# One hybrid decoder step on one core: the weighted values of a cache group placed between the score passes of the next

### What does this kernel compute?

```python
def fox_sample(k_past, v_past, logf_past, q, k, v, logf):      # 8 sequences, 12 heads of 64
    lp = logf_past
    suffix = (cumsum(lp, axis=1, reverse=True) - lp).transpose(0, 2, 1)
    g = cumsum(logf, axis=1).transpose(0, 2, 1)
    s_past = einsum('bqhd,bkhd->bhqk', q, k_past) * scale + g[..., :, None] + suffix[..., None, :]
    s_new = einsum('bqhd,bkhd->bhqk', q, k) * scale + g[..., :, None] - g[..., None, :]
    p = softmax(concatenate([s_past, where(causal, s_new, -inf)], axis=-1))
    return einsum(p[..., :n_past], v_past) + einsum(p[..., n_past:], v)

def fox_prompt(q, k, v, logf):                                   # 512 tokens, 12 heads, blocks of 128 queries
    sc = einsum('bqhd,bkhd->bhqk', qb, k) * scale + cb[..., :, None] - cum[..., None, :]
    return einsum('bhqk,bkhd->bqhd', softmax(where(causal, sc, -inf)), v)
```

### Which lines change?

On TensorE, a group's score passes are taken apart. Pass 0 is followed by the first prompt step of the group, then comes pass 1, and ahead of each of the passes 2 to 5 stand two value pages of the group before, all eight in all. The bias is added in 4 products of 128 columns instead of 16 of 32. The second prompt step follows, then the turning of the probabilities and the weighting of a finished head. Pass 0 now waits for the copy of the last group's probabilities, where it waited for the exponential. ScalarE and VectorE order their own work to match; the turning of the key pages is split around the prompt's maxima and divisors, with the last two pages behind the divisors of the second prompt step.

```diff
 def prompt_step(n):
-    if n >= NT + 1 and (n - 1) % NT == 0 and n <= NSTEP + 1:
-        weigh((n - 1) // NT - 1)
...
-def score_group(g):
+def score_part(g, n):
     b = g // GS
-    pe.wait_ge(sem("k_turned"), GP * (g + 1))
+    if n == 0:
+        pe.wait_ge(sem("k_turned"), GP * (g + 1))
+        pe.wait_ge(sem("queries_staged"), b + 1)
+        if g:
+            pe.wait_ge(sem("probs_in"), g)
+        pe.wait_ge(sem("outputs_placed"), max(g - 1, 0) // GS)
+    for c in range(CG):
+        for q in range(4):
+            r = slice(32 * q, 32 * q + 32)
+            mm(ps[32 * c:32 * c + 32, 4 + q, 0:256], qcur[r, b % 2, c, n // 2, n % 2, :],
+               group_keys(q, g, 2 * HC * c + n), start=(n == 0), stop=False, skip_group_check=True)
+
+def add_bias(g):
     pe.wait_ge(sem("bias_turned"), g + 1)
-    pe.wait_ge(sem("queries_staged"), b + 1)
-    if g:
-        pe.wait_ge(sem("exp_done"), g)
-    pe.wait_ge(sem("outputs_placed"), max(g - 1, 0) // GS)
-    for n in range(2 * HC + 1):
-        for c in range(CG):
-            for q in range(4):
-                r = slice(32 * q, 32 * q + 32)
-                if n < 2 * HC:
-                    w = qcur[r, b % 2, c, n // 2, n % 2, :]
-                    x = group_keys(q, g, 2 * HC * c + n)
-                else:
-                    w, x = head_row[r, 32 * c:32 * c + 32], bias_T[r, g % 2, :]
-                last = mm(ps[32 * c:32 * c + 32, 4 + q, 0:256], w, x, start=(n == 0), stop=(n == 2 * HC))
+    for q in range(4):
+        r = slice(32 * q, 32 * q + 32)
+        last = mm(ps[:, 4 + q, 0:256], head_row[r, :], bias_T[r, g % 2, :], start=False, stop=True,
+                  skip_group_check=True)
     last.then_inc(sem("scored"), 1)
...
 def turn_out(b):
     pe.wait_ge(sem("out_scaled"), b + 1)
+    pe.wait_ge(sem("probs_in"), min(GS * (b + 1) + 1, NG))
...
 for g in range(NG):                          # TensorE
-    score_group(g)
+    score_part(g, 0)
+    prompt_step(2 * g)
+    score_part(g, 1)
+    for n in range(2, 2 * HC):
+        if g:
+            weigh_page(g - 1, 2 * (n - 2))
+            weigh_page(g - 1, 2 * (n - 2) + 1)
+        score_part(g, n)
+    add_bias(g)
     if g % GS == GS - 2 and new < NB:
         turn_new(new)
-    if g:
-        for p in range(GP // 2, GP):
-            weigh_page(g - 1, p)
+    prompt_step(2 * g + 1)
     if g % GS == GS - 2 and new < NB:
         weigh_new(new)
-    prompt_step(2 * g)
     turn_probs(g)
-    for p in range(GP // 2):
-        weigh_page(g, p)
+    if g % 2 == 0 and 2 <= g <= 2 * H:
+        weigh(g // 2 - 1)
     if g % GS == GS - 3 and new < NB:
         score_new(new)
     if g % GS == 0 and b:
         turn_out(b - 1)
-    prompt_step(2 * g + 1)
-for p in range(GP // 2, GP):
+for p in range(GP):
     weigh_page(NG - 1, p)
...
 for g in range(NG):                          # ScalarE
     if 1 <= 2 * g - 1 < NSTEP:
-        exp_prompt(2 * g - 1)
-    if 0 <= 2 * g - 2 < NSTEP:
-        take_turned(2 * g - 2)
-    exp_group(g)
-    if 1 <= 2 * g - 1 < NSTEP:
         take_turned(2 * g - 1)
-    take_probs(g)
     if 2 * g < NSTEP:
         exp_prompt(2 * g)
+    exp_group(g)
+    if 2 * g < NSTEP:
+        take_turned(2 * g)
+    take_probs(g)
+    if 2 * g + 1 < NSTEP:
+        exp_prompt(2 * g + 1)
...
 for g in range(NG):                          # VectorE
-    turn_pages(g + 1, range(0, 3))
-    if 1 <= 2 * g - 1 < NSTEP:
-        divisors(2 * g - 1)
+    turn_pages(g + 1, range(0, 1))
+    if 2 * g < NSTEP:
+        maximum(2 * g)
+    turn_pages(g + 1, range(1, 3))
+    if 2 * g < NSTEP:
+        divisors(2 * g)
     shift_group(g)
...
-    if 2 * g < NSTEP:
-        maximum(2 * g)
+    turn_pages(g + 1, range(3, 4))
+    if 2 * g + 1 < NSTEP:
+        maximum(2 * g + 1)
+    if g + 1 < NG:
+        turn_bias(g + 1)
     if g % 2 == 1 and g >= 3 and g // 2 - 1 < H:
         head_out(g // 2 - 1)
-    turn_pages(g + 1, range(3, 4))
-    if g + 1 < NG:
-        turn_bias(g + 1)
-    turn_pages(g + 1, range(4, 5))
-    if 2 * g < NSTEP:
-        divisors(2 * g)
-    turn_pages(g + 1, range(5, 8))
+    turn_pages(g + 1, range(4, 6))
+    if 2 * g + 1 < NSTEP:
+        divisors(2 * g + 1)
+    turn_pages(g + 1, range(6, 8))
...
-    if 2 * g + 1 < NSTEP:
-        maximum(2 * g + 1)
```

### Where does the old version spend its time?

One profiled execution on the slowest core, in us unless ns is written; L12 is line 12 of the kernel. 1 busy time (PEld: TensorE's weight loads), 2 busy tenths in 40 slices (PEclk: granted clock), 3 DMA queues, 4 the chain that ended last, 5 costly groups with the idle time before them and its releaser, 6 DMA issues.

```text
span 2256.5 us, 41057 instructions
## 1 busy us (share of the span) xinstructions
PE 2010.6 (89%) x16827; PEld 1490.6 (66%) x16827; DVE 1052.1 (47%) x1915; ACT 344.1 (15%) x796; POOL 196.5 (9%) x260
## 2 busy tenths in 40 slices
PE   6999587787778666989999999999997899999996
PEld 3777355555555443767777777677775677777774
DVE  4441556666566554453334444223455533344443
ACT  2002122122212111012221000111011022210002
POOL 1400000000000000200001222000001000002220
PEclk9999789999999977999999999999898999999998
DMA  4210688888889898122222222312111122222221
GB/s 164 75 38 4 249 308 318 312 308 314 307 312 328 295 351 335 67 75 75 75 75 75 75 75 75 112 39 75 46 36 64 58 75 75 75 75 75 75 75 42
DMA packets 127606, 320.40 MB, mean 142 GB/s; under 512 B 9852, under 2 KB 10130, under 8 KB 127294
## 3 DMA queue, kind: packets, MB, share of 16 engines
q1 hardware_dynamic: 123874, 304.65, 37.2%
q0 software_dynamic: 3296, 12.98, 1.6%
q10 hardware_dynamic: 252, 0.16, 0.0%
HBM read 309.20 MB, written 8.55 MB: 141 GB/s over the span
## 4 chain that ended last, share of the span: by engine, by line
PE 86%; issue 4%; DVE 4%; DMA 2%; ACT 2%; SPq 1%; ACTq 0%; POOL 0%; DVEq 0%
PE ps L837 50%; PE ps L1023 7%; PE ps L1045 4%; PE ps L1140 3%; PE ps L1141 3%; PE ps L969 2%; PE ps L968 2%; PE ps L980 2%; PE ps L752 1%; PE ps L753 1%; ACT wring L1445 1%; PE ps L781 1%; PE ps L1032 1%; PE ps L992 1%; PE ps L782 1%
## 5 line engine op out<-in xcount | busy, mean ns | idle before, releaser
L837 PE MATMUL ps<-work 128*128 128x288 f32 x1152 | 294.8, 409 | 12.0 <-DVE work L1640 7.8
L837 PE MATMUL ps<-xn,wring 128*128 128x288 f32 x1008 | 268.9, 410 | 16.7 <-DVE xn L1593 15.7
L837 PEld LDWEIGHTS ps<-work 128*128 128x128 f32 x1152 | 220.6, 192 | 74.7 <-issue 13.4
L837 PE MATMUL ps<-big,wring 128*128 128x288 f32 x944 | 252.9, 412 | 7.6 <-DVE big L2141 7.6
L1857 DVE STREAM_TRANSPOSE work<-work 128x768 f32<-128x768 f32 x256 | 238.2, 957 | 39.2 <-DMA work<-in_cache_k 38.5
L837 PEld LDWEIGHTS ps<-xn,wring 128*128 128x128 f32 x1008 | 193.4, 192 | 71.8 <-issue 16.5
L837 PEld LDWEIGHTS ps<-big,wring 128*128 128x128 f32 x944 | 182.2, 194 | 59.4 <-DVE big L2141 8.5
L1023 PE MATMUL ps<-work,big 32*32 32x256 f32 x6144 | 149.1, 414 | 59.5 <-issue 43.4
L1667 DVE TENSOR_TENSOR work<-ps,work 128x288 f32<-128x288 f32 x72 | 33.0, 458 | 321.1 <-PE ps L837 321.1
L685 POOL TENSOR_TENSOR h<-h,xn 128x288 f32<-128x288 f32 x96 | 106.1, 1108 | 812.5 <-DVE xn L1674 697.7
L1045 PE MATMUL ps<-wring 128*32 128x192 f32 x2048 | 123.6, 384 | 48.1 <-ACT wring L1445 34.5
(11 more groups left out here) (346 smaller groups left out, 2458.1 us busy)
## 6 DMA issues: line engine op xcount, KB each, us to landing
work<-in_cache_k SPq DMA_DIRECT2D x256, 384.0 KB, 5.7
wring<-in_cache_v SPq DMA_DIRECT2D x256, 384.0 KB, 7.9
wring<-in_w_up SPq DMA_DIRECT2D x16, 2048.0 KB, 8.2
wring<-in_w_down SPq DMA_DIRECT2D x16, 2048.0 KB, 7.8
wring<-in_w_in_odd SPq DMA_DIRECT2D x6, 2048.0 KB, 8.1
wring<-in_w_in_even SPq DMA_DIRECT2D x5, 2048.0 KB, 9.0
big<-in_w_out_even SPq DMA_DIRECT2D x2, 2048.0 KB, 16.7
wring<-in_w_out_odd SPq DMA_DIRECT2D x2, 2048.0 KB, 8.6
```

The lines of the kernel that those rows point to most:

```text
L837: last = mm(bank, w[:, k, :], x[:, k, :], start=k == 0 and not onto, stop=k == 3, skip_group_check=onto)
```

### What were the times without the change?

| what | value |
|---|---|
| time, median of 3 runs | 2256.04 us (2252.41 to 2258.34) |
| the profiled execution's own time | 2258.42 us |
| its span in the trace | 2256.5 us |
| TensorE (PE) busy | 2010.6 us, 89% |
| VectorE (DVE) busy | 1052.1 us, 47% |
| ScalarE (ACT) busy | 344.1 us, 15% |
| key pages, value pages loaded | 256 and 256, 384 KB each |
| score products, L1023 | 149.1 us busy, 59.5 us idle before them, 43.4 of it "issue" |
| value products, L1045 | 123.6 us busy, 48.1 us idle before them, 34.5 of it behind ACT L1445 |

### Did it help?

Run time went up by 4.2%.

The changed kernel takes 2349.66 us (median of 4 runs, 2348.14 to 2352.7) against 2255.31 us of the kernel before, run beside it: a ratio of 1.042 with a 95% interval of 1.0401 to 1.0439. It is 94 us slower, outside the predicted range. Its profiled execution has a span of 2350.7 us.

The account below looks back on a forecast made before the run. TensorE was taken to bound the prompt groups, DMA close behind: 19.2 us a group against 18.6, so 24 x 0.6 = 14 us more, less a little where DMA sets the pace, giving 2268 us, range 2234 to 2298 us.

Parts of the forecast that it names:

- 12 us more: Whole kernel: 2268 us predicted, from 14 us more over 24 prompt groups, less a little where DMA sets the pace.
- the sum: One prompt group after the change: 8.6 + 4.5 + 0.75 + 2.9 + 2.15 + 0.3 = 19.2 us against 18.6.
- the bias: On TensorE, after the score passes of a prompt group: adding the bias was put at 0.75 us, at the same rate.
- the rest of the pause: In the score burst on TensorE: about 0.3 us expected to remain of a 2.5 us pause that no wait explains.
- the new wait: TensorE, last score to next group's first: estimated 8.6 us, with about 4.5 us of work left there while keys are turned.
- The pause in the scores: TensorE's score burst: value pages between passes lower the issue rate, so the pause falls from about 2.5 to 0.3 us.
- The group of 18.6 us: One prompt group before the change, from score start to score start, with TensorE setting the pace; base for the 24 groups.
- The last seven groups: Groups at the kernel's end: expected to stay near 17.3 us each, the time of 16 key or value pages by DMA.

### Why was the prediction wrong in size?

**The main cause.** The prediction forecast 12 us more; 94 us more were measured. Moving the value pages between the score passes takes them out of the stretch behind the scores, where TensorE has to wait for the last key pages anyway. In a group with prompt steps that costs 3.35 us: 2.4 us because TensorE then does more of its work at half clock, and 0.95 us of longer idle time. With the pages alone put back in their old places the kernel took 2254.8 us, as before the change (ratio 0.9996, 0.9973 to 1.0019). The loss of 94 us is made of 80.3 us in the 24 groups with prompt steps, 12.3 us in the last seven, and 2 us elsewhere.

**The half clock behind the wait, left out of the sum.** This is the step that failed. The prediction added the score passes (4.5 us), the bias, the value pages (2.9 us) and a prompt step (2.15 us), 10.6 us with the rest of the pause, by rows of the kernel before that had run at a granted 1.00; that the new wait could lower the clock stood in the sum with nothing. Measured were 13.8 us. With the change TensorE idles 3 to 5 us in one piece ahead of pass 0 (the first of a group's six score passes). In the group traced from 663.7 us on, it then runs the first prompt step at a granted 0.50 (1.2 GHz); from 340 to 700 us the clock was 0.79 against 0.93. Its work for a group grew from 16.3 to 18.7 us, 2.4 x 24 = 58 us by the clock. Five products that nobody reads, put into that wait in each group, add work and shorten nothing else; they brought the clock back to 0.94 and the time to 2305.1 us, 44.6 us less. That is less than 58 us because part of it turned into waiting: idle time and filler together came to 5.5 us for a group (21.8 - 16.25) where the idle time had been 4.95 us. The Trainium skill ("TensorE: Matmul & The Clock Gate", section "Part 1: The HAM clock gate") says that half rate is the engine's default and that activity lifts it; the trace agrees, 0.50 right after the wait and 1.00 from 673.2 us on, when the passes had kept TensorE busy.

**The new wait: seen, but 1.3 us too small.** The prediction put 8.6 us between the last score and the next group's first; the mean was 9.9 us, 10.6 in even groups and 9.1 in odd ones. One thing missed was that in even groups ScalarE copied the group's probabilities only after a copy that waits for the weighting of a finished head. With that order turned round, the even groups' time from the maximum behind the last score to the next pass 0 fell from 10.6 to 9.35 us, and the kernel's to 2332.5 us. Also missed was that in one of every four groups pass 0 waits about 1 us more, for the placing of a finished sequence's outputs. What is left over 8.6 us no run takes apart.

**The pause in the scores: right in size.** It was expected to shrink from 2.5 us to about 0.3 us. The pauses for which no wait is shown, 40.5 us ahead of score products from 340 to 700 us, left no entry there after. The reason given, that the products are issued at a lower rate, is not shown: what the pauses are, no run tells. That gain was spent: idle time for a group, its length less TensorE's work, went from 20.3 - 16.3 = 4.0 us to 23.65 - 18.7 = 4.95 us, now in one long piece.

**The base: one group taken for all.** The group of 18.6 us on which the sum rested was a short one; the mean was 20.3 us. Against the mean the same sum would have made a group 1.1 us shorter, so that the forecast pointed to slower owes something to the short base. The sum of 19.2 us for a group after the change stands against 23.65 us measured: 1.3 us is the gap, and 3.2 us is the stretch from the first score to the last (13.8 us where 10.6 were added up). Filling the wait with products that nobody reads took 2.1 us off that stretch; the other 1.1 us no run takes apart.

**The last seven groups.** They were forecast to stay near 17.3 us each, by DMA alone. They had been 18.5 us and became 20.3 us. With the value loads left out they took 129.4 us in all, as before the change (129.7 us) and not 142.0 us, while the groups with prompt steps did not move (567.7 against 567.6 us). So late value loads cost 12 us here, and are ruled out as the cause of the 80 us. That run alone does not tell the time of the loads from their volume; but with all loads and the value pages in their old places the last seven groups took 124.4 us, so it is not the volume alone.

**What stays open.** With the wait filled, 35 us of the 80 are left in the prompt groups, 1.5 us each. By the same sum they are waiting: TensorE's work is back at 16.25 us against 16.3 us, while idle time and filler make 5.5 us against 4.0 us of idle time before the change. What sets that wait there, no run took apart; in one group of that run the chain goes through a key load of 6.60 us (from 650.15 us on), so the loads may have a part in it.

### What carries over to other kernels?

Work that can be done during a wait is worth more there than as padding against a pause elsewhere: before moving it, list what the engine will have left to do until the next releaser, and follow that releaser's own chain across the engines. Rows taken at full clock price a stretch only as long as the clock stays there, and here one longer idle piece ahead of it was enough to lose it; compare idle pieces by their length, not only by their sum. Take the base of a sum from the mean over all groups, not from one.

### What did the runs show of the hardware that was not expected?

- TensorE's idle share hardly changed, 20% before and 21% after from 340 to 700 us, yet the granted clock fell from 0.93 to 0.79. Before, the entries of that idle time were pauses of at most 3.5 us between dense work; after, there was one wait of up to 5.3 us for a group.
- Adding ten matmul records for a group to a waiting TensorE made the kernel 44.6 us faster.
- The pauses without a wait in the burst of small score products were 10.3 us in 360 us, and not 40.5 us, in the run with the value pages in their old places, where a prompt step stood between pass 0 and pass 1 and the bias was four products. What the pauses are, no run shows.
